# Filler products in TensorE's waits, 128-column square sums, small steps of mixer 1 placed earlier, and a first norm by pairs

### What is the reference?

```python
for l in range(2):                                   # first network
    mod = c @ w_ada[l] + b_ada[l]
    shift, scale, gate = jnp.split(mod, 3, axis=-1)
    h = _layer_norm(x, 1e-5) * (1.0 + scale[:, None, :]) + shift[:, None, :]
    proj = h @ w_in[l]
    ...
    y = jnp.concatenate([y_attn, y_conv, y_four], axis=-1) @ w_out[l]
    x = _layer_norm(ALPHA * x + (1.0 + gate[:, None, :]) * y, 1e-5) * ln_g[l] + ln_b[l]

def _rmsnorm(x, w):                                  # second network, ahead of and behind each part
    return x * lax.rsqrt(jnp.mean(x * x, -1, keepdims=True) + 1e-6) * w

def _swiglu(x, w_gate, w_up, w_down):
    return (jax.nn.silu(x @ w_gate) * (x @ w_up)) @ w_down
```

### What does the change do?

Five things are done. `stay_busy` puts float32 products of constants with a row of small weights, whose results nobody reads, after the last sum of a norm and between the parts of one; more of them stand ahead of the first norm and between the last steps of the group norm. The sums of squares of `rms_of` are made as 128 equal columns, and the root reads one of each 128. In the mixer of layer 0 the sums per head are dealt out, one head after each block of a unit, and some small steps of ScalarE and VectorE stand ahead of the eviction of the unit. The mean of the first norm is added up on TensorE from four sums of pairs. The shift rows are computed one side after the other, with their loads in another order.

```diff
+            shift_load(0)
+            load(0, "k", 0)
+            shift_load(1)
+            load(1, "k", 1)
             sp.dma_start(BIG[:, 22:24, :], c_in).then_inc(c_copies_in, 16)
-            for u in range(KT):
-                sp.dma_start(scale_chunk(u), w_ada[0][:, 2 * u:2 * u + 2, :]).then_inc(scale_in[u], 16)
+            load(2, "k", 2)
+            scale_loads(0, 1)
+            shift_load(2)
+            scale_loads(1, 3)
+            shift_load(3)
+            scale_loads(3, KT)
...
+            def shift_rows(side):
+
+                for k in range(KT):
+                    if k % 4 == 0:
+                        pe.wait_ge(shift_in[2 * side + k // 4], 16)
+                    ins = mm(PS[side][0:1, :], v("c", k), tile(32 + KT * side + k), start=(k == 0), stop=(k == KT - 1))
+                step(ins, "modrow", side)
...
+            def stay_busy(bank, *widths):
+
+                for w in widths:
+                    mm(bank[:, 0:w], cst("onesD"), SMALL[:, 0:w])
+
             def rms_of(norm, *parts):
 
                 for n, (squares, after) in enumerate(parts):
+                    if n:
+                        stay_busy(PS[6], T // 2)
                     pe.wait_ge(*after)
                     for tt in range(TT):
-                        ins = mm(PS[7][:, tt:tt + 1], squares[:, col(tt)], cst("onesD", 0, 1),
+                        ins = mm(PS[7][:, col(tt)], squares[:, col(tt)], cst("onesD"),
                                  start=(n == 0 and tt == 0), stop=(n == len(parts) - 1))
                 step(ins, "ms", norm)
 
@@
                 spread(("post", name))
+                stay_busy(PS[6], T, T // 2)
@@ layer_norm
-                    pe.wait_ge(*dve_done("xsum"))
-                    step(mm(PS[6][:], cst("onesD"), tile(0)), "mean", norm)
+                    for _ in range(5):
+                        mm(PS[3][:, 0:2 * P], cst("onesD"), VEC[:, 0:2 * P])
+                    for i in range(4):
+                        pe.wait_ge(*dve_done("xpair", i))
+                        ins = mm(PS[6][:], cst("onesD"), tile(4 + i), start=(i == 0), stop=(i == 3))
+                    step(ins, "mean", norm)
@@
                     step(mm(PS[7][:], cst("onesD"), tile(KT - 1), start=False), "ms", norm)
+                    stay_busy(PS[5], *[T] * 5, T // 2)
@@
                     step(mm(PS[7][:], cst("onesD"), tile(7), start=False), "ms", norm)
+                    stay_busy(PS[5], *[T] * (8 if norm == ("pln", DEPTH - 1) else 5))
@@ even_mixer, TensorE
-                        key_sums()
+                        for h in range(4):
+                            key_sums(h)
+                            part(j, 4 + h, 5 + h)
...
                     elif j == 18:
-                        gla_squares()
-                        decay_rows()
+                        decay_rows(0)
+                        gla_squares(0)
+                        gla_squares(1)
+                        decay_rows(1)
+                        gla_squares(2)
+                        gla_squares(3)
+                        part(j, 4, 5)
                         turn_keys(2)
                         turn_keys(3)
                     elif j == 19:
-                        query_sums()
+                        for h in range(4):
+                            part(j, 4 + h, 5 + h)
+                            query_sums(h)
                         gla_scale(0)
@@ rwkv
                 for stage in range(4):
                     group_norm(3, stage)
+                    stay_busy(PS[7], T // 2)
@@ even_mixer, ScalarE
+                    if j == 18:
+                        turned_keys(2)
+                        turned_keys(3)
+                        act.wait_ge(*pe_done("glams"))
+                        a(small(C_GSD), PS[7][:, 0:16], ACT.Sqrt, "glasd", bias=v("eps6"), chain=False)
                     if j > LEAD:
                         high(u0 + j + SPLIT)
...
-                    elif j == 18:
-                        act.wait_ge(*pe_done("glams"))
-                        a(small(C_GSD), PS[7][:, 0:16], ACT.Sqrt, "glasd", bias=v("eps6"), chain=False)
-                        turned_keys(2)
-                        turned_keys(3)
@@ first_norm, VectorE
-                dve.wait_ge(x_loaded[0], 16)
-                d(ve.tensor_tensor(tile(0), X[:, 0, :], X[:, 1, :], ALU.add))
-                for k in range(2, KT):
-                    dve.wait_ge(x_loaded[k // 2], 16)
-                    d(ve.tensor_tensor(tile(0), tile(0), X[:, k, :], ALU.add), *(("xsum",) if k == KT - 1 else ()))
+                for i in range(4):
+                    dve.wait_ge(x_loaded[i], 16)
+                    d(ve.tensor_tensor(tile(4 + i), X[:, 2 * i, :], X[:, 2 * i + 1, :], ALU.add), "xpair", i, chain=False)
@@ even_mixer, VectorE
+                    if j == 18:
+                        dve.wait_ge(*pe_done("glams"))
+                        fade_difference(0)
+                        fade_difference(1)
+                        dve.wait_ge(*act_done("glasd"))
+                        d(ve.reciprocal(small(C_GRSTD), small(C_GSD)), "glarstd", chain=False)
+                    elif j == 20:
+                        for tt in range(TT):
+                            key_products(tt)
+                    elif j == 21:
+                        start_inverse(0)
+                        start_inverse(1)
                     scaled(j)
```

More of the change, by code:

```diff
@@ L375, in load, with shift_load, scale_loads @@
                              views[kind][:, at:at + 1, :]).then_inc(w_loaded[u % SLOTS], 16)
-            for i in range(4):
+            def shift_load(i):
                 sp.dma_start(BIG[:, 32 + 4 * i:36 + 4 * i, :], w_shift[:, 4 * i:4 * i + 4, :]).then_inc(shift_in[i], 16)
-                if i < LEAD:
-                    load(i, "k", i)
-            sp.dma_start(BIG[:, 22:24, :], c_in).then_inc(c_copies_in, 16)
-            for u in range(KT):
-                sp.dma_start(scale_chunk(u), w_ada[0][:, 2 * u:2 * u + 2, :]).then_inc(scale_in[u], 16)
+            def scale_loads(a, b):
+                for u in range(a, b):
+                    sp.dma_start(scale_chunk(u), w_ada[0][:, 2 * u:2 * u + 2, :]).then_inc(scale_in[u], 16)
+            shift_load(0)
+            load(0, "k", 0)
+            shift_load(1)
+            load(1, "k", 1)
+            sp.dma_start(BIG[:, 22:24, :], c_in).then_inc(c_copies_in, 16)
+            load(2, "k", 2)
[4 more added lines that the diff above has]
+            scale_loads(3, KT)
             load(LEAD, "k", LEAD)
@@ L434, in drain, with shift_columns @@
                 pe.wait_ge(*pe_so_far())
[L436 to L450, removed]
+            def shift_rows(side):
[4 more added lines that the diff above has]
+                step(ins, "modrow", side)
+            def shift_columns(side):
+                pe.wait_ge(*act_done("modrow", side))
+                for u in range(4):
+                    ins = mm(PS[7][:, 4 * side + u:4 * side + u + 1], GATE[0:1, 2 + side, col(u)], v("one")[0:1])
+                step(ins, "mod", side)
             def product(o, wh, wl, h, low, start, stop):
@@ L863, in gla_outputs, with token_sums, key_sums @@
                         step(ins, "o", "gla", h)
[L865 to L869, removed]
-                    return ins
-                def key_sums():
-                    pe.wait_ge(*act_done("gexps"))
-                    step(token_sums(PS[7], lambda h: tile(DRAW + h), lambda h: act_done("l2sq", 4 + h)), "ksum")
+                def token_sums(o, h, source, after):
+                    pe.wait_ge(*after)
+                    for tt in range(TT):
+                        ins = mm(o[:, 4 * tt + h:4 * tt + h + 1], source[:, col(tt)], cst("ones1", 0, 1))
+                    return ins
+                def key_sums(h):
+                    if h == 0:
+                        pe.wait_ge(*act_done("gexps"))
+                    ins = token_sums(PS[7], h, tile(DRAW + h), act_done("l2sq", 4 + h))
+                    if h == 3:
+                        step(ins, "ksum")
                 def turn_keys(h):
@@ L888, in turn_keys, with gla_squares, decay_rows @@
                     step(ins, "ktok", h)
[L890 to L904, removed]
+                def gla_squares(h):
+                    if h == 0:
+                        pe.wait_ge(*act_done("kdec", 1))
+                    pe.wait_ge(*act_done("glasq", h))
+                    for tt in range(TT):
+                        ins = mm(PS[7][:, 4 * tt + h:4 * tt + h + 1], GSQ[h][:, col(tt)], cst("ones128", 0, 1))
+                    if h == 3:
+                        step(ins, "glams")
+                def decay_rows(g):
+                    pe.wait_ge(*act_done("glasq", g))
+                    pe.wait_ge(*dve_done("gcrows", g))
+                    mm(PS[3 + g][:], cst("blk1"), GC_ROWS[g], stop=False)
+                    step(mm(PS[3 + g].rearrange("p (h c) -> p h c", c=CH), cst("ident"),
```

(40 more changed lines are left out.)

### What did one profiled run look like?

One profiled execution on the slowest core, in us unless ns is written; L12 is line 12 of the kernel. 1 busy time (PEld: TensorE's weight loads), 2 busy tenths in 40 slices (PEclk: granted clock), 3 DMA queues, 4 the chain that ended last, 5 costly groups with the idle time before them and its releaser, 6 DMA issues.

```text
span 2804.0 us, 37625 instructions
## 1 busy us (share of the span) xinstructions
PE 2671.4 (95%) x15612; PEld 2129.8 (76%) x15612; DVE 1558.8 (56%) x2235; ACT 1033.9 (37%) x1537; POOL 18.8 (1%) x39
## 2 busy tenths in 40 slices
PE   7999799989999999999999999999999898999997
PEld 4766576668888778787888887888876787788886
DVE  6975877585244663634642447424466875553344
ACT  3354535443233354224422234322346522432222
POOL 0100000000000000000000000000000000000000
PEclk9999999999999998999999999999999999999999
DMA  8611231122332321102223223233232100232322
GB/s 312 236 56 60 79 124 53 60 76 91 98 106 76 105 75 38 39 31 68 83 84 112 92 88 98 89 100 99 80 100 68 53 19 2 83 100 86 108 78 72
DMA packets 71448, 243.90 MB, mean 87 GB/s; under 512 B 7920, under 2 KB 8176, under 8 KB 70256
## 3 DMA queue, kind: packets, MB, share of 16 engines
q1 hardware_dynamic: 66240, 222.11, 24.6%
q0 software_dynamic: 5040, 19.40, 1.9%
HBM read 239.38 MB, written 2.10 MB: 86 GB/s over the span
## 4 chain that ended last, share of the span: by engine, by line
PE 87%; DVE 7%; ACT 3%; issue 2%; DMA 1%; SPq 0%; DVEq 0%; ACTq 0%
PE bank L426 86%; ACT work L1478 1%; DVE work L2132 1%; PE bank L631 1%; DMA work<-w_ada 1%; ACT weights_high L1544 1%; DVE residual L2132 1%; DVE weights_low L2149 1%; DVE work L2327 0%; ACT silu_gate L1478 0%; DVE work L2350 0%; DVE rstd L2139 0%; ACT normed L1478 0%; ACT L1478 0%; DMA residual<-x_in 0%
## 5 line engine op out<-in xcount | busy, mean ns | idle before, releaser
L426 PE MATMUL bank<-normed,weights_high 128*128 128x512 f32 x4848 | 1542.7, 399 | 34.0 <-ACT normed L1478 34.0
L426 PEld LDWEIGHTS bank<-normed,weights_high 128*128 128x128 f32 x4848 | 914.7, 191 | 261.5 <-issue 75.8
L426 PE MATMUL bank<-normed,weights_low 128*128 128x512 f32 x2424 | 955.9, 394 | 0.0
L1544 ACT ACTIVATE weights_high<-ring 128x1024 fp32r<-128x1024 f32 (+2 forms) x431 | 421.0, 980 | 870.7 <-PE bank L426 870.5
L2149 DVE TENSOR_TENSOR weights_low<-ring,weights_high 128x1024 fp32r<-128x1024 f32 (+2 forms) x431 | 484.0, 1125 | 420.8 <-ACT weights_high L1544 416.6
L426 PEld LDWEIGHTS bank<-normed,weights_low 128*128 128x128 f32 x2424 | 462.2, 191 | 97.9
L426 PE MATMUL bank<-hidden,weights_high 128*128 128x512 f32 x1408 | 433.4, 389 | 0.0
L426 PEld LDWEIGHTS bank<-hidden,weights_high 128*128 128x128 f32 x1408 | 264.3, 188 | 54.8
L2523 DVE TENSOR_TENSOR silu_gate<-bank,rstd 128x512 f32<-128x512 f32 x176 | 120.9, 690 | 324.8 <-PE bank L426 324.7
L426 PE MATMUL bank<-hidden,weights_low 128*128 128x512 f32 x704 | 273.9, 389 | 0.0
L426 PE MATMUL bank<-work 64*64 64x64 f32 (+6 forms) x1600 | 145.1, 312 | 8.8 <-DVE work L3003 5.3
(11 more groups left out here) (266 smaller groups left out, 1917.9 us busy)
## 6 DMA issues: line engine op xcount, KB each, us to landing
ring<-w_k SPq DMA_DIRECT2D x303, 512.0 KB, 3.5
ring<-w_d SPq DMA_DIRECT2D x64, 384.0 KB, 3.0
ring<-w_d SPq DMA_DIRECT2D x64, 320.0 KB, 2.9
work<-w_ada POOLq DMA_DIRECT2D x32, 512.0 KB, 6.4
work<-w_shift SPq DMA_DIRECT2D x4, 1024.0 KB, 12.6
work<-w_ada SPq DMA_DIRECT2D x7, 512.0 KB, 18.0
constants<-cst_in SPq DMA_DIRECT2D x1, 2176.0 KB, 19.8
residual<-x_in SPq DMA_DIRECT2D x4, 512.0 KB, 6.9
```

The source lines that it names most:

```text
L426: return pe.matmul(o, lhsT, rhs, start=start, stop=stop, skip_group_check=True)
L1544: nc.scalar.activation(WH[:, u % SPLIT, 0:w], RING[:, u % SLOTS, 0:w], ACT.Copy).then_inc(unit_high, 1)
```

### What were the times without the change?

| what | value |
|---|---|
| median of 3 runs | 2804.79 us (2803.03 to 2806.2) |
| profiled execution, its own time | 2805.82 us |
| its span | 2804.0 us |
| mean granted clock of TensorE | 0.974 |
| TensorE (PE) busy | 2671.4 us, 95% |
| VectorE (DVE) busy | 1558.8 us, 56% |
| ScalarE (ACT) busy | 1033.9 us, 37% |
| share of TensorE in the chain that ended last | 87% |
| longest wait of TensorE by cause: ScalarE's normed tiles | 34.0 us in 11 waits, the longest 9.7 us |
| an undisturbed stretch of that chain, from 1330.54 us | 1586 products in 362.88 us |

### What was expected?

TensorE was taken as the bound, busy for 95% of the span. Norms 14 us, mixer 8, beginning 3 (perhaps less one) and group norm 1 were put together at about 26, less 2 for weak fillers: 2781 us, between 2766 and 2795.

### Did it help?

Faster: a run takes 1.5% less time than it did.

The changed kernel took 2763.22 us (median of 5 runs, 2759.91 to 2764.26) against 2804.79 us: a ratio of 0.985, with a 95% interval of 0.9837 to 0.9864, so 41.6 us less. The profiled execution after took 2759.91 us, its span is 2757.9 us, and its mean granted clock 0.993 against 0.974.

The account below looks back on a forecast made before the run.

Parts of the forecast that it names:

- the term of mixer 1: Mixer of layer 0: dealt sums and earlier small steps should return about 8 us, though their one-column products remain.
- the 1 us that later waits were to take back: Beginning: later waits on modulation weights may take back one of the about 3 us that pairs save.
- some 18 us of clock: Windows from 1000 to 1160 us: this much lost to the lower clock, nearly half of it real work.
- 1.2 and 3.1 us of idle time in two windows: Mixer of layer 0: idle time in two stretches that show clocks of 0.76 and 0.79.
- seven norms whose following products ran slowly: Two norms in the first network, five in the second: about 14 us if the fillers hold the clock.
- 1.7 us for this place: After a norm: about 3.5 us of work at the lower clock costs 1.7 us, which fillers should save.
- the predicted net 2 us: First norm's mean: pairs save about 3 us of the 8.96 us wait; later waits may take back one.
- The group norm: Group norm: the change was to give 1 us there.

### Why was the prediction wrong?

The prediction was 2781 us with 2766 us as the lower end; the kernel took 2763.2 us. The way was right. The failed step is the term of mixer 1, the mixer of layer 0: it was put at 8 us and gave 23 us. The terms also add up to 26 us only without the 1 us that later waits were to take back, and to 25 us with it, which changes little.

**Main cause: the mixer of layer 0, 23 us.** With the changes of this mixer alone, in the kernel before, the time fell by 23.0 us of the 41.6 us, from 2804.25 to 2781.30 us (ratio 0.9925, 0.9912 to 0.9937), and in its trace TensorE's clock was 1.00 throughout the mixer. Of the 23.3 us between the starts of the same products in the traces before and after, some 7 us were waits of TensorE and 16 us its lower clock. With this mixer alone put back in the changed kernel, 19.9 us of the gain were gone (2783.14 us).

**The step that failed.** The prediction said that the windows from 1000 to 1160 us "lose some 18 us of clock, nearly half of it real work", and that dealt sums and earlier steps return about 8 us. The 18 us were already the loss: a window of 20 us at clock 0.76 has lost 4.8 us of full speed. They were halved once more, as if the engine had been idle for half of the time at the lower clock. It was busy in nearly all of it, by the trace in 33 of 34 us between 1026 and 1206 us. Over the four stages with a lowered clock, from 1056 to 1156 us, the loss was 10 x 0.34 + 14 x 0.24 + 18 x 0.28 + 22 x 0.23 = 16.9 us; measured from 1026 to 1206 us, the same products got 23.3 us faster, 7.3 us of them idle time (9.3 us before, 2.0 us after, from the busy column) and so 16.0 us clock. The waits were the second omission: the prediction named 1.2 and 3.1 us of idle time in two windows, but gave them no term of their own. Another 2.3 us came in unit 10 of the same mixer, where sums of the decay stand behind two more blocks; the kernel with the mixer's changes alone gained as much there.

The Trainium skill says the same of the price in "TensorE: Matmul & The Clock Gate", section "Terms": the penalty is the time at the lower clock times one minus the clock's share. The trace agrees: 33.8 us at half speed (twice 16.9 us) would cost 16.9 us, and 16.0 us came back.

**The norms came near in the sum, but not place by place.** The prediction gave 14 us to seven norms whose following products ran slowly, 1.7 us to each and the rest to their sums. By the starts of the same products in both traces the five norms of the second network gave 11.3 us behind them, 2.3 us each, and the two of the first network 0.2 and 1.0 us: 12.5 us. So the near sum is in part luck. Nor are the fillers the whole reason: leaving them out cost only 7.1 us (2770.30 us). The rest by subtraction, 41.6 - 23.0 - 7.1 = 11.5 us, would fall to the beginning and the 128-column sums if the parts add up; these were not tried alone.

**The fillers of the first network held the clock in some executions only.** Five and a half products took 4.9 us ahead of the second block's input and left 1.98 us idle, and in the profiled execution the products still ran at the lower clock soon after: the stretch of 364 products went from 88.21 to 88.01 us. The prediction had 1.7 us for this place. In two other profiled executions with the same fillers, of kernels that differ only in the mixer, the clock held and the stretch took 86.42 us, 1.8 us less than before.

**The beginning gave more.** The first product of the first projection started at 41.31 us instead of 45.96 us, 4.65 us against the predicted net 2 us, and the later waits on modulation weights took none of it back: the lead was 5.0 us at 141 us and 5.2 us at 581 us. One execution of each is not exact here: in five other traces with the new beginning that product started between 39.22 and 40.52 us, in one other with the old beginning at 44.27 us. The group norm, with what follows it up to the next long stretch of products, gave 2.8 us instead of 1 us.

**What stays open.** Which of the two parts of mixer 1 holds the clock is not settled. With the one-column sums put back in rows of 16 the runs went from 2764.7 to 2779.4 us, with the small steps of ScalarE and VectorE late again from 2764.1 to 2780.1 us. The clock of a place falls in one execution and holds in another of nearly the same program; only with both parts undone did every run lose about 20 us. The 4.2 us between the shortest runs with late steps and with early ones are about the waits alone; the other 12 to 16 us come and go with the clock, whose mean was 0.994 in the shortest run with late steps and 0.987 in the longest.

### What carries over to other kernels?

Price a lowered clock from the windows as length times one minus the granted clock, check in the busy column whether the engine worked through it, and do not halve the result again. Look for the cause ahead of the fall in runs of small products as well as in waits: in these traces a row of such products counted as busy time, and the clock of the long products behind it fell. Compare starts of the same products in two traces rather than busy time, which stayed at 2671 us while 46 us of span went away.

### What did the hardware show that was not expected?

The clock fell without any idle time. With 16 one-column sums in a row (3.73 us) TensorE was busy for all of the 8 us around, and the granted clock was 0.64 in the window behind them; with the same sums made as 128 columns, in one execution, it stayed at 1.00. At this place the clock fell in all three traces of kernels with the 16 narrow sums in a row, and in one of the four traces with the sums dealt out.

Identical instructions got different clocks. The same sums, dealt out one head after each block and reached by the same program, ran at 1.00 in the changed kernel's trace; in the trace of the kernel with the small steps late again, which differs only behind that place, the clock was 0.54 for 11 us from there on. Runs of one program were up to 16 us apart, the longer ones at a lower mean clock, so a median of three or four runs of such a kernel can lie anywhere between.

The beginning shows the same. The program of TensorE up to the first projection is one and the same in the changed kernel and in five of its variants. From 14 to 18 us, at the sums of the first norm, the granted clock was 0.59 in the changed kernel's trace and 1.00 in the five others, and the same 8 products took 8.83 instead of 7.13 us. So the 39.22 us at which the first projection began without the fillers, against 41.31 us with them, are not a cost of the fillers: those that were left out stand only later in the program.
